# Where ScalarE loads the tables of Sqrt, Silu and Exp in a two-model transformer kernel

### Which function is being tuned?

```python
def rmsnorm(x, g):
    y = xf * lax.rsqrt(jnp.mean(xf * xf, axis=-1, keepdims=True) + EPS) * g
def gla_mixer(h, ...):                       # layer 1: gated linear attention
    log_a = jax.nn.log_sigmoid((h @ w_a1) @ w_a2 + b_a) / GLA_TAU
    ...
    o = rmsnorm(o, g_out)
    return (o * jax.nn.silu(r)) @ w_out
def dsa_mixer(h, ...):                       # layer 2: attention over selected keys
    c = rmsnorm(c, g_kv)
    ...
    p = jax.nn.softmax(logits, axis=-1)
def retention_mixer(hn, ...):                # layer 3
    on = (of - mu) * lax.rsqrt(var + GN_EPS) * gn_g
    return (jax.nn.silu(gate) * on) @ w_o
def mla_mixer(hn, ...):                      # layer 4: latent attention
    cq = rmsnorm_2(hn @ w_q_a, q_a_norm_g)
    ...
    p = jax.nn.softmax(sc, axis=-1)
def swiglu(h, w_in, w_out):                  # after each mixer
    gate, up = jnp.split(h @ w_in, 2, axis=-1)
    return (jax.nn.silu(gate) * up) @ w_out
```

### Which lines change?

A helper `table` runs a function on one column of a spare tile, so that the table of this function is loaded at that place. It is called for Sqrt at the start of `wide` and in `rows_h`, for Silu behind the root of each feed-forward part, and for Exp in three places: after the first norm's token root, and after the roots `dct` and `mqt`. Two such instructions that stood there already are only written in the new form.

```diff
+            def table(function):
+
+                e.activation(spare[:, 0:1], one[:, :], function)
+
             def wide(stage, parts, i, n0, g):
+                table(ACT.Sqrt)
                 for j in range(4):
                     for p in range(parts):
                         for c in range(2):
...
             def rows_h(s_done, i, g):
 
                 hi()
+                table(ACT.Sqrt)
                 for k in range(KC):
                     x_hi(i, k, NM, g(k), (s_done, k + 1))
                 hi()
...
                             root(("n", 2 * f + 1), float(D), eps6, rbc[:, n0:T])
+                            table(ACT.Silu)
                             silu(0)
...
             w.wait_ge(s_const, 4)
-            e.activation(spare[:, 0:1], one[:, :], ACT.Sqrt)
+            table(ACT.Sqrt)
...
             e.activation(token, token, ACT.Sqrt, bias=eps6[:, :], scale=1.0 / D).then_inc(s_tr, 1)
+            table(ACT.Exp)
             hi()
             hi()
...
                     root("dct", 256.0, eps6, rst[0][:, :])
+                    table(ACT.Exp)
...
                     root("mqt", 768.0, eps6, rst[1][:, 0:TQ])
+                    table(ACT.Exp)
...
             ffn(3, NM, lambda t: None)
-            e.activation(spare[:, 0:1], one[:, :], ACT.Sqrt)
+            table(ACT.Sqrt)
```

### What does the profiler show before the change?

How to read it: one execution, slowest core, us unless ns; L and a number is a source line. 1 busy time by engine, 2 the same in 40 slices (tenths; PEclk the granted TensorE clock), 3 DMA queues, 4 the chain that set the end, 5 groups by cost and what they waited for, 6 DMA issues and landing times.

```text
span 1433.5 us, 26896 instructions
## 1 busy us (share of the span) xinstructions
PE 1394.1 (97%) x11056; PEld 1372.8 (96%) x11056; DVE 954.0 (67%) x1520; ACT 691.2 (48%) x1117; POOL 275.5 (19%) x273
## 2 busy tenths in 40 slices
PE   7999999999989999999999999999999999899998
PEld 7999999999989999999999999999999999899997
DVE  5668766656875767668566786766557775766653
ACT  5555544444644544444333564544444554544442
POOL 1024100022053000032233553000023302200021
PEclk9999999999999999999999999999999999999999
DMA  7424566555422655554444455555555552365551
GB/s 233 147 89 152 174 186 191 174 192 176 138 99 89 205 174 191 173 192 147 147 149 136 132 167 174 177 176 177 162 168 158 153 176 89 119 205 182 188 182 68
DMA packets 225489, 229.57 MB, mean 160 GB/s; under 512 B 13576, under 2 KB 218632, under 8 KB 225368
## 3 DMA queue, kind: packets, MB, share of 16 engines
q1 hardware_dynamic: 224432, 225.98, 48.9%
q10 hardware_dynamic: 936, 1.87, 0.6%
HBM read 226.51 MB, written 1.33 MB: 159 GB/s over the span
## 4 chain that ended last, share of the span: by engine, by line
PE 87%; DVE 7%; ACT 2%; issue 2%; POOL 2%; DMA 0%; POOLq 0%; DVEq 0%; ACTq 0%
PE ps L489 26%; PE ps L491 25%; PE ps L490 25%; DVE ul L1431 2%; PE ps L719 1%; PE ps L793 1%; PE ps L561 1%; DVE xl L1437 1%; POOL arena L2129 1%; PE ps L531 1%; PE ps L533 1%; PE ps L532 1%; ACT xh L955 1%; PE ps L708 1%; PE ps L555 1%
## 5 line engine op out<-in xcount | busy, mean ns | idle before, releaser
L949 ACT ACTIVATE uh<-raw 128x1024 fp32r<-128x1024 f32 (+4 forms) x455 | 449.1, 994 | 513.5 <-PE ps L491 468.7
L489 PE MATMUL ps<-xh,uh 128*128 128x272 f32 (+1 forms) x2160 | 631.3, 292 | 11.8 <-DVE xl L1437 8.0
L1431 DVE TENSOR_TENSOR ul<-raw,uh 128x1024 fp32r<-128x1024 f32 (+4 forms) x455 | 528.6, 1168 | 159.8 <-PE ps L491 129.8
L491 PE MATMUL ps<-xh,ul 128*128 128x272 f32 (+1 forms) x2160 | 619.9, 287 | 0.0
L490 PE MATMUL ps<-xl,uh 128*128 128x272 f32 (+1 forms) x2160 | 617.9, 286 | 0.0
L489 PEld LDWEIGHTS ps<-xh,uh 128*128 128x128 f32 x2160 | 409.2, 189 | 18.5 <-issue 12.1
L490 PEld LDWEIGHTS ps<-xl,uh 128*128 128x128 f32 x2160 | 408.8, 189 | 1.3
L491 PEld LDWEIGHTS ps<-xh,ul 128*128 128x128 f32 x2160 | 409.0, 189 | 0.0
L489 PE MATMUL ps<-ah,uh 128*128 128x272 f32 (+1 forms) x1104 | 319.7, 290 | 3.0 <-ACT ah L1077 2.7
L491 PE MATMUL ps<-ah,ul 128*128 128x272 f32 (+1 forms) x1104 | 315.1, 285 | 0.0
L490 PE MATMUL ps<-al,uh 128*128 128x272 f32 (+1 forms) x1104 | 314.9, 285 | 0.0
(11 more groups left out here) (253 smaller groups left out, 1168.7 us busy)
## 6 DMA issues: line engine op xcount, KB each, us to landing
raw<-in_ffn_w SPq DMA_DIRECT2D x60, 1024.0 KB, 5.2
raw<-in_ffn_w_in SPq DMA_DIRECT2D x44, 1024.0 KB, 5.2
raw<-in_ret_w_in SPq DMA_DIRECT2D x24, 1024.0 KB, 5.2
raw<-in_ffn_w_out SPq DMA_DIRECT2D x16, 1024.0 KB, 5.0
raw<-in_gla_w_in SPq DMA_DIRECT2D x12, 1024.0 KB, 6.1
raw<-in_ret_w_o SPq DMA_DIRECT2D x8, 1024.0 KB, 5.0
raw<-in_dsa_w_in SPq DMA_DIRECT2D x7, 1024.0 KB, 5.3
raw<-in_ffn_w_out SPq DMA_DIRECT2D x8, 768.0 KB, 4.3
```

Of the source, the lines that this page charges most:

```text
L489: e.matmul(ps[:, 0:n1 - n0], hi[:, k, :], x.hi[:, k0 + j, n0:n1], start=first and j == 0, stop=False)
L491: i = e.matmul(ps[:, 0:n1 - n0], lo[:, k, :], x.hi[:, k0 + j, n0:n1], start=False, stop=last and j == len(ks) - 1)
L949: i = e.activation(unit_hi(u)[:, :, cols], a, ACT.Copy)
L1431: i = e.tensor_tensor(unit_lo(u)[:, :, cols], a, unit_hi(u)[:, :, cols].bitcast(F32), ALU.subtract)
```

### How fast was the old version?

| what | value |
|---|---|
| median of 3 runs | 1436.95 us (1436.87 to 1436.99) |
| profiled execution | 1435.41 us, span 1433.5 us |
| TensorE busy | 1394.1 us, 97% of the span |
| VectorE busy | 954.0 us, 67% |
| ScalarE busy | 691.2 us, 48% |
| GpSimd busy | 275.5 us, 19% |
| mean granted TensorE clock | 0.991 of full speed |
| one table load of ScalarE | 1.28 us |

### Did it help?

About level: a run takes 0.23% less time than it did.

The changed kernel takes 1432.57 us in the median of 15 runs (1430.55 to 1434.59), the kernel before 1436.30 us in 15 runs (1434.51 to 1437.88). The medians differ by 3.7 us. The ratio is 0.9977, with a 95% interval from 0.9970 to 0.9984, which is between 2.3 and 4.3 us less. The prediction was 1436.5 us with a range from 1435.2 to 1437.4 us. Single executions of either kernel differ by 3 to 4 us, so the cause has to be read from traces and from many runs, not from one time.

The account below looks back on a forecast made before the run. The prediction took TensorE to bound the kernel, with ScalarE busy for only half of the span. It summed 1436.95 - 0.5 (Exp load at the gates) + 0.1 (`rows_h`) to about 1436.5 us, range 1435.2 to 1437.4 us.

Parts of the forecast that it names:

- One load on the chain: Exp's load in the first layer's gates, 1.28 us; moving it wins about 0.5 us, as TensorE idles only 0.48 us there.
- the load for the silu: Feed-forward part: this load already runs ahead of its wait, and ScalarE then still waits 0.98 us for VectorE; no gain.
- those for the softmax: Softmax: the load ends 3.00 us before VectorE delivers the first operand, so moving it gains nothing.
- the root's load of a feed-forward part: Start of a feed-forward part: TensorE is busy for all of 12.00 us, so an earlier root wins nothing.
- In `rows_h`: Loads before a ScalarE and VectorE chain: 1.48 us fits idle times of 1.87 and 1.52 us, the second by 0.04.
- The cost of 0.1 us that was allowed: Allowance added to the forecast time for the loads in `rows_h`, whose second fit was by only 0.04 us.
- 1.28 us for a load and 0.20 us for its instruction: Each moved load takes 1.28 us, and each new place costs one more instruction of 0.20 us on one column.
- The sum, 1436.95 - 0.5 + 0.1: Whole kernel: 1436.95 us, less 0.5 for Exp's load at the gates, plus 0.1 allowed for `rows_h`; about 1436.5 us.
- The range, 1435.2 to 1437.4 us: Whole kernel: the span of times given around the predicted 1436.5 us.
- The chance of 0.91 for a change within 0.2%: Whole kernel: no change by the 0.2% bound (2.9 us), chance 0.91; faster 0.05, slower 0.04.

### Why was the prediction wrong, and what the runs showed?

**Main cause.** One of the moved loads carries most of the gain: Sqrt for the root of the norm that leads into the retention layer. With that load alone moved, the kernel took 1433.50 us where the kernel before took 1436.16 (ratio 0.9978, 0.9968 to 0.9987); the whole change has a ratio of 0.9977. It works in two ways.

- It held up VectorE, and VectorE held up TensorE. In the kernel before, the load of 1.28 us ran at 664.0 us, VectorE waited 1.02 us for the root, and TensorE was busy for 9.30 of the 12 us from 672 us on; with the load moved it is busy for 10.32 us. That is 1.0 us. That TensorE's waiting is only the sign of it was shown by filling the wait at 673.9 us with eight more matmuls: the following wait fell from 1.7 to 0.7 us, with the load moved as without, so that the work cost nothing at this place.
- With it moved, all that follows came 1.0 us earlier, and a stretch of 3.41 us at half clock near 1176 us, in latent attention, disappeared, which is 1.7 us (the changed kernel was 1.84 us ahead at 1174.93 us and 3.52 us ahead at 1224.50 us). TensorE's waits of 1.6 and 0.53 us in front of it are the same with and without it. The profiles of the kernel before and of four variants show the clock from 1170 to 1185 us at 0.89; those of the changed kernel and of four variants show it at 1.00. The test was to make all that follows later with the load where it was, by 1.0 us of added work at 954 us (in the kernel before a new wait of TensorE came with it, 1.8 us in all). The kernel before then has full clock there and takes 1436.03 us, no more than without the work (ratio 0.9999, 0.9989 to 1.0008). The changed kernel has the half clock again and takes 1436.10 us, and its gain is gone (ratio to the kernel before 1.0000, 0.9991 to 1.0009).

**Point by point.**

- One load on the chain, that of Exp at the gates, worth 0.5 us. The place was right: with that load moved, TensorE's 0.48 us of idle time there are gone. Moved alone it showed no gain at the end: 1435.41 us against 1436.16 (ratio 0.9995, 0.9986 to 1.0003), and a profiled span of 1433.5 us in both. The step that failed is that it was taken for the only one. It was drawn from the root at the start of a feed-forward part, where TensorE is busy for all of 12.00 us, and carried over to every root that the Sqrt in `wide` serves. The root in front of the retention layer is no such root. VectorE makes two reciprocals and the rotary tables from it before it can read TensorE's products out, and it is busy for 11.97 of 12 us after that. The list of TensorE's waits of the kernel before had the line, 1.0 us for VectorE's `tmp` in the retention code; it was not followed back to the load.
- Nothing to be won from the load for the silu, those for the softmax, and the root's load of a feed-forward part. Right. With all the moved loads but the two at the gates and at the retention layer, the kernel took 1435.42 us against 1436.16 (ratio 0.9998, 0.9989 to 1.0007), with the same profiled span, 1433.5 us.
- In `rows_h`, a stage in which ScalarE and VectorE hand over in turn, 1.48 us of load and instruction fit into idle times of 1.87 and 1.52 us of ScalarE, the second with 0.04 us to spare. Right. The idle times became 0.36 us and nothing, and TensorE lost no time to it. The cost of 0.1 us that was allowed did not show.
- 1.28 us for a load and 0.20 us for its instruction. Right: the load at 17.81 us ends at 19.09, and the small instruction starts at 19.10. The Trainium skill, ScalarE: Activation LUTs, section What ACT_TABLE_LOAD costs, gives 1283 ns for the load, which agrees, and a drain of about 1380 ns beside it; no such time is seen in this trace, neither here nor where the root followed its load at 665.26 us.
- The sum, 1436.95 - 0.5 + 0.1. It lacked 1.0 us for the retention layer and 1.7 us for the clock. In the two profiles the changed kernel is ahead by 0.6 us at 456.53 us, by 1.65 at 681.85, by 1.84 at 1174.93, by 3.52 at 1224.50 and by 3.7 at the end. So the steps are 0.6 us up to 456.53 us, behind the gates, 1.1 at the retention layer, 0.2 up to latent attention, 1.7 for the clock and 0.2 behind it; the two of 0.2 us were not followed to a cause.
- The range, 1435.2 to 1437.4 us. It was made of terms of the sum alone. The times of one kernel spread over 3 to 4 us, with a mean clock from 0.987 to 0.993 in the runs of the kernel before. The clock was a term put at nothing without a reason. The kernel before had a stretch at half clock behind TensorE's waits, and for such a kernel the range needs a term for one stretch, 1.7 us either way. The chance of 0.91 for a change within 0.2% is neither borne out nor refuted: the ratio is 0.23% below one, and its interval (0.16 to 0.30%) holds the bound.

A fall of the clock is the start of a stretch at half clock. Counted from the chip's other falls, the place in time parts the ten profiles more clearly than counted from the start of the program. From the first instruction, TensorE's first matmul behind the wait of 1.6 us starts at 1174.59 us in one profile with full clock (the Sqrt load moved and TensorE's later wait filled with matmuls) and at 1174.85 us in one with half clock (the Exp load moved alone). The clock also falls near 408 us in every profile, at 406.9 to 409.1 us. Counted from that fall, the same matmul starts 766.6 to 767.4 us later in the five profiles with half clock at 1176 us, 765.5 to 765.6 us later in four with full clock, and 768.4 us later in the fifth. The Trainium skill, TensorE: Matmul & The Clock Gate, Part 1, says that the gate looks at TensorE's activity by a clock of its own that a kernel's start doesn't reset. The traces agree in that the fall near 408 us comes up to 2.2 us apart in them. Even so the mean clock, from 8 to 28 runs of each kernel, was 0.9913 to 0.9924 in the five kernels with full clock there and 0.9899 to 0.9907 in the five with half clock, so chance alone doesn't decide it. What stays open is how the chip decides; that single executions of one kernel differ because their falls stand elsewhere is likely but not shown.

### What carries over to other kernels?

Follow each moved load to its own consumer: the load of a root can be harmless in several places and cost its full wait in one more, where the engine behind it has more to make from it and no slack; the list of waits of the engine that sets the end shows which. When a change of 1 us comes out as 3 us, look at the granted clock in windows of both traces before another cause is sought, and test it by adding the same time somewhere harmless. A gain that consists of clock can be lost again by a later change that moves the work by a microsecond, as the added 1.0 us did here. The part of this gain to count on is the 1.0 us at the retention layer; the 0.5 us at the gates was won there but, with that load moved alone, was gone at the end of the trace.

### What was not expected of the hardware?

The same added work was free in one kernel and cost the whole gain in the other, mostly through the clock: eight matmuls of 0.125 us each at 954 us, 1.0 us in all, left the kernel before at 1436.03 us (1436.09 without them) and took the changed kernel from 3.7 us below the kernel before to the same 1436.10 us. In each pair of traces one stretch of 3.41 us at half clock came or went, 0.89 against 1.00 in the mean from 1170 to 1185 us, behind TensorE waits of 1.6 and 0.53 us that are equal in all. It is not the only fall that moves: from 460 to 480 us, ahead of the added work, both kernels with it show 6.83 us at half clock and the two without it 3.41, so one trace of each would not have settled it.
